# Input combinations by VectorE, the first pair's T2 ahead of other work, and a bias table's way through DRAM moved behind the first layer's weight sums

## The chip, the cores and the metric

The kernel runs on one core of one Trainium2 chip. The core has a TensorE (PE in the profile), a VectorE (DVE), a ScalarE (ACT), a GpSimd (POOL) and a SyncE (SP), each with its own stream of instructions, and 16 DMA engines that all queues share. The metric is the device time of one execution in microseconds, as the median of several runs.

## The reference

What is computed is a small network on 256 tokens of width 1024, in float32: a Conformer convolution block, a differential attention block, each followed by a SwiGLU feed-forward stage and a gated projection, and then a second block with three gated branches. Two pieces of it matter here.

```
def swiglu(x, w_gate, w_up, w_down):                      # once per layer, two layers
    return (jax.nn.silu(x @ w_gate) * (x @ w_up)) @ w_down # 1024 -> 2816 -> 1024

dist = q_pos[:, None] - k_pos[None, :]                     # in the attention of layer 1
bias = jnp.transpose(rel_bias[t5_bucket(dist)], (2, 0, 1))
logits = jnp.einsum('bhcqd,bhckd->bhcqk', q_blk, k) + bias[None, :, None]
logits = jnp.where(dist >= 0, logits, -jnp.inf)
```

The bias depends on the distance of two positions alone, so for each head it is one row of numbers, shifted by one for each query.

## The kernel before

**Precision.** Every float32 product is made of three passes in TensorE's faster float32r format. A value is split into a high part (rounded, written by ACT) and a low part (value minus high part, written by DVE or POOL), and PE runs high x high, high x low and low x high. For weights these are the tiles `w_hi` (L1197) and `w_lo` (L1743 by DVE, L1009 by POOL for a few pieces).

**Weights.** All weights come as 161 pieces of 128 x 2048 numbers (1 MB), in the order in which PE uses them. SP loads them into four buffers (`raw`); a buffer is loaded again when its low part has been written. `w_hi` and `w_lo` have three buffers each, and a buffer is free when PE has used it (`w_used`). ACT's and DVE's `feed` and `ahead` write the high and the low parts in the order of the pieces; between them, in a fixed order of the program, they do everything else.

**Feed-forward stages.** The 2816 hidden columns are eleven steps of 256 (gate and up columns side by side). Steps 0, 1 and 10 are plain; 2 to 9 are taken in four pairs, each with the Strassen-like scheme of seven products in place of eight. With B11, B12, B21, B22 the four blocks of a pair's weights, the products use B11, B22, B21 and the sums T1 = B11 + B12, T2 = T1 + B22, T3 = T2 + B21 and T4 = B12 + B22. T1, T4 and T3 are summed by DMA: a first half is loaded into the tile `sums` and a second half is added to it by an accumulating DMA of POOL's queue, which may only start when the first half has landed. T2 is an addition of DVE (`second_sum`, L1859) of T1 and the buffer of B22; T3 is added onto it in place by the DMA. The order of PE in a pair is B11, T1, T2, B22, a down product, B21, T4, a down product, T3; a down product of an earlier step needs the hidden tile turned (four transposes, L530), and that in turn needs the gate products of that step (`gated`, L1844), which DVE makes from ACT's silu.

**Input combinations.** T1, T2, B22 and T4 are multiplied by four combinations q of the input's quarters. They are the same for all four pairs of a layer, so they are made once, in `first_sums`: POOL makes them from `x_f32` (L1104 to L1107), ACT rounds them to `q_hi` (L1284), at the end of step 0, and POOL writes `q_lo` (L1114). Then ACT goes on to step 1, whose first piece of work is the high part of B11 of pair 0.

**Order around the change.** The order is written out by hand for each engine. On DVE, step 0 is: low parts of pieces 15 and 16 with the two gate products between them; step 1: low part of B11 (piece 17), low part of the turned hidden tile, low part of T1, two gate products, and then T2's sum. On POOL, ahead of the feed-forward stage of layer 0, stand: the write of the bias table to DRAM (L1070), the first half of T1 and, when that has landed, its second half, the two reads of the table from DRAM (L1080, L1082), the row factor of the normalization (`h_factor`, L1089 to L1091), `first_sums`, and then `weight_sums`, which issues the DMAs of all the other sums, each behind the wait for its buffer.

**Bias table.** One row of 384 numbers for each of 8 heads is written 128 times to DRAM (`toep`, 1.5 MB) and read back with a row step of 383, so that each partition gets its row shifted by one (`toep_t`). The first reader is the masking of the logits in layer 1 (L2127), which waits for it.

## Time and profile before

Three runs took 1025.53, 1027.07 and 1027.51 us, median 1027.07. The profiled execution took 1025.2, of which 1023.4 are the span from the first to the last instruction.

| | value |
|---|---|
| span, profiled execution's time, median of three runs | 1023.4, 1025.2, 1027.07 us |
| busy: PE, DVE, ACT, POOL | 1004.1, 730.1, 577.2, 166.1 us |
| PE idle behind DVE's `w_lo` | 3.3 us, 5 times, longest 1.8 |
| PE idle behind DVE's gate products (L1844) | 2.5 us, 2 times, longest 1.3 |
| PE idle behind ACT's copy of T1's product (L1301) | 1.5 us, once |
| ACT idle before `q_hi` (L1284), layer 0 and layer 1 | 5.7 and 2.6 us |
| bytes moved by the 16 DMA engines | 225.23 MB, 220 GB/s over the span |

PE is busy for 98% of the span, so the other engines matter where PE waits for them. A busy share alone doesn't tell that PE runs at full speed: the profile also gives the clock that TensorE was granted, as a share of full speed. In a row of the kind "in order of time" the number in brackets is how long the engine stood idle ahead of that row, and the name behind the arrow is what ended the wait. Several equal instructions in a row are merged, with their count behind an x.

### The profile page before, as it was taken

Reading aid. Unit: us, or ns where it says so; the run is one execution under the profiler, and the core shown is the slowest. Engines: PE = TensorE matmul, PEld = TensorE weight load, DVE = VectorE, ACT = ScalarE, POOL = GpSimd, SP = SyncE. Lnnn points to the kernel's source line nnn. Section 1 sums busy time; section 2 is a strip of 40 time slices with the busy share of each in tenths; the row PEclk is TensorE's granted clock in tenths of the full one; section 3 lists DMA queues with packets and bytes.
Section 4 is the critical chain, followed back from the end, with each engine's and each line's share of the span. In section 5 each row is a group of like instructions: output and inputs, shape, how many; then the busy total and the mean of one; then the engine's idle time right before and its main releaser. Section 6 shows DMA issues by size and latency. Waiting matters only on the chain.

```text
span 1023.4 us, 13573 instructions
## 1 busy us (share of the span) xinstructions
PE 1004.1 (98%) x5398; PEld 845.8 (83%) x5398; DVE 730.1 (71%) x866; ACT 577.2 (56%) x697; POOL 166.1 (16%) x140
## 2 busy tenths in 40 slices
PE   8999989999999999998999999999999999999997
PEld 8967868877888888886888888788888889999886
DVE  6986778779757666768988857676463657777564
ACT  6427466567566668666676647654535453444433
POOL 4991431010020320171110001100000000000000
PEclk9999989999999999999999999999999999999999
DMA  8866899999743632869999864565455345545531
GB/s 320 259 201 123 263 298 336 321 290 313 285 165 128 237 128 84 283 232 245 346 336 342 256 232 172 199 234 196 165 206 202 127 165 208 198 171 172 204 118 42
DMA packets 35422, 225.23 MB, mean 220 GB/s; under 512 B 4248, under 2 KB 6808, under 8 KB 9504
## 3 DMA queue, kind: packets, MB, share of 16 engines
q1 hardware_dynamic: 24480, 171.45, 45.4%
q0 software_dynamic: 7856, 49.73, 19.6%
q10 hardware_dynamic: 3024, 3.18, 1.3%
q8 instruction: 43, 0.70, 0.3%
q14 instruction: 19, 0.16, 0.0%
HBM read 221.14 MB, written 3.21 MB: 219 GB/s over the span
## 4 chain that ended last, share of the span: by engine, by line
PE 76%; DVE 9%; issue 6%; DMA 4%; ACT 3%; POOL 2%; POOLq 0%; DVEq 0%; ACTq 0%
PE bank L393 52%; PE bank L515 9%; DMA arena<-in_ws 4%; DVE bank L2020 4%; PE bank L381 3%; PE bank L380 3%; PE bank L379 3%; DVE w_lo L1743 2%; PE bank L429 2%; PE bank L530 1%; DVE arena L1859 1%; PE bank L621 1%; ACT w_hi L1197 1%; PE bank L782 0%; DMA u_scr<-arena 0%
## 5 line engine op out<-in xcount | busy, mean ns | idle before, releaser
L1743 DVE TENSOR_TENSOR w_lo<-raw,w_hi 128x2048 fp32r<-128x2048 f32 x149 | 350.4, 2359 | 139.0 <-ACT w_hi L1197 135.8
L1197 ACT ACTIVATE w_hi<-raw 128x2048 fp32r<-128x2048 f32 x160 | 306.0, 1914 | 129.4 <-PE bank L393 110.0
L393 PE MATMUL bank<-w_hi,x_hi 128*128 128x512 f32 x544 | 149.5, 397 | 0.2
L393 PE MATMUL bank<-w_hi,x_lo 128*128 128x512 f32 x544 | 145.7, 390 | 0.0
L393 PE MATMUL bank<-w_lo,x_hi 128*128 128x512 f32 x544 | 145.7, 390 | 0.0
L393 PEld LDWEIGHTS bank<-w_hi,x_lo 128*128 128x128 f32 x544 | 102.1, 188 | 21.8
L393 PEld LDWEIGHTS bank<-w_lo,x_hi 128*128 128x128 f32 x544 | 102.1, 188 | 21.4
L393 PEld LDWEIGHTS bank<-w_hi,x_hi 128*128 128x128 f32 x544 | 99.0, 188 | 21.1 <-issue 1.8
L1197 ACT ACTIVATE w_hi<-arena 128x2048 fp32r<-128x2048 f32 x32 | 61.6, 1926 | 58.3 <-DMA arena<-in_ws 30.6
L393 PE MATMUL bank<-w_hi,z_hi 128*128 128x512 f32 x320 | 94.3, 394 | 0.1
L393 PE MATMUL bank<-w_lo,z_hi 128*128 128x512 f32 x320 | 93.4, 391 | 0.2
L393 PE MATMUL bank<-w_hi,z_lo 128*128 128x512 f32 x320 | 92.8, 390 | 0.0
L1743 DVE TENSOR_TENSOR w_lo<-arena,w_hi 128x2048 fp32r<-128x2048 f32 x32 | 72.6, 2285 | 4.0 <-ACT w_hi L1197 4.0
L380 PE MATMUL bank<-x_lo,w_hi 128*128 128x256 f32 x256 | 72.4, 283 | 0.0
L381 PE MATMUL bank<-x_hi,w_lo 128*128 128x256 f32 x256 | 72.4, 283 | 0.0
L379 PE MATMUL bank<-x_hi,w_hi 128*128 128x256 f32 x256 | 72.4, 283 | 0.0
L393 PEld LDWEIGHTS bank<-w_lo,z_hi 128*128 128x128 f32 x320 | 59.8, 188 | 14.1 <-DVE w_lo L1743 1.9
L393 PEld LDWEIGHTS bank<-w_hi,z_lo 128*128 128x128 f32 x320 | 60.1, 188 | 12.8
L393 PEld LDWEIGHTS bank<-w_hi,z_hi 128*128 128x128 f32 x320 | 58.9, 188 | 12.1 <-issue 0.6
L1009 POOL TENSOR_TENSOR w_lo<-raw,w_hi 128x2048 fp32r<-128x2048 f32 x11 | 50.8, 4622 | 108.7 <-ACT w_hi L1197 97.7
L1179 POOL TENSOR_SCALAR st<-st 128x1 f32<-128x1 f32 x2 | 0.5, 225 | 301.9 <-ACT arena L1238 301.9
L379 PEld LDWEIGHTS bank<-x_hi,w_hi 128*128 128x128 f32 x256 | 49.1, 192 | 0.0
(282 smaller groups left out, 1472.4 us busy)
## 6 DMA issues: line engine op xcount, KB each, us to landing
raw<-in_ws SPq DMA_DIRECT2D x160, 1024.0 KB, 5.0
arena<-in_ws POOLq DMA_DIRECT2D x40, 1024.0 KB, 12.8
arena<-u_scr ACTq DMA_DIRECT2D x16, 142.0 KB, 5.1
arena<-in_rows POOLq DMA_DIRECT2D x2, 1024.0 KB, 5.3
toep<-bias_row POOLq DMA_DIRECT2D x1, 1536.0 KB, 34.5
h<-in_x_tok SPq DMA_DIRECT2D x2, 512.0 KB, 4.1
raw<-in_ws SPq DMA_DIRECT2D x2, 512.0 KB, 7.7
arena<-in_rows POOLq DMA_DIRECT2D x2, 512.0 KB, 5.7
```

What stands on the lines that cost most here:

```text
L379: pe.matmul(dst, s_hi, m_hi, start=first, stop=False)
L380: pe.matmul(dst, s_hi, m_lo, start=False, stop=False)
L381: return pe.matmul(dst, s_lo, m_hi, start=False, stop=last)
L393: ins = pe.matmul(dst, tok(a_part, k, t), w_part[:, s, c], start=first and j == 0 and i == 0, stop=last and j == 2 and i == len(ks) - 1)
L429: ins = pe.transpose(banks[b][:, k * P:(k + 1) * P], src[:, k * P:(k + 1) * P], ident[:, :])
L515: ins = pe.matmul(banks[b][:, :], a_part[:, k, :], w_part[:, o % SPLIT, k * 512:(k + 1) * 512], start=start and j == 0 and k == 0, stop=j ...
L530: ins = pe.transpose(banks[t_bank][:, k * SEQ + t * P:k * SEQ + (t + 1) * P], hids[i % 3][:, t, k * P:(k + 1) * P], ident[:, :])
L621: pe.matmul(banks[b][:, 0:P], ones[:, :], ident[:, :], start=True, stop=True)
L1009: pool.tensor_tensor(w_lo[:, g % SPLIT, :], operand(g), w_hi[:, g % SPLIT, :].bitcast(F32), ALU.subtract).then_inc(S("lo_pool"), 1)
L1197: act.activation(w_hi[:, g % SPLIT, :], operand(g), ACT.Copy).then_inc(hi_done, 1)
L1743: dve.tensor_tensor(w_lo[:, g % SPLIT, :], operand(g), w_hi[:, g % SPLIT, :].bitcast(F32), ALU.subtract).then_inc(lo_done, 1)
L2020: ins = dve.scalar_tensor_tensor(out=y_odd[:, f % 2, :] if tap == TAPS - 2 else sums[c], in0=shifted, scalar=w, in1=sums[c], op0=ALU.mult, ...
```

## The change

Three things move. The two steps of the bias table's way through DRAM (write, and two reads) leave POOL's order ahead of layer 0's feed-forward stage; the write now stands behind all of layer 0's weight sums, the reads behind the row factor that follows. The four input combinations and `q_lo` are made by DVE in step 0 of each feed-forward stage, with ACT's `q_hi` ahead of the high part of piece 16 (it was behind the step). And T2's sum for pair 0 stands at the head of step 1 on DVE, ahead of B11's low part.

```diff
--- before.py
+++ after.py
@@ -1064,10 +1064,6 @@
             low(10)
 
 
-            pool.wait_ge(S("bias_row"), 1)
-            pool.wait_ge(S("bias_masked"), 1)
-            pool.wait_ge(S("ld_u0"), 128)
-            pool.dma_start(toep, bias_row[:, :].unsqueeze(1).to_broadcast([HEADS, P, 384])).then_inc(S("toep_out"), 16)
             pool.memset(one_32nd, 1.0 / LANE).then_inc(S("one_32nd"), 1)
             pool.wait_ge(S("y_var"), 2)
             pool.tensor_tensor(st[:, 84:86], st[:, 82:84], st2[:, 56:58], ALU.pow).then_inc(S("y_r"), 1)
@@ -1075,12 +1071,6 @@
             first_part(0)
             biased(1)
             second_part("T1", 0, PAIRS[0])
-            pool.wait_ge(S("h_done"), 4)
-            pool.wait_ge(S("toep_out"), 16)
-            pool.dma_start(toep_t[:, :, 0:SEQ], bass.AP(toep.tensor, P - 1, [[383, P], [P * 384, HEADS], [1, SEQ]])) \
-                .then_inc(S("ld_toep"), 16)
-            pool.dma_start(toep_t[:, :, SEQ:384], bass.AP(toep.tensor, 2 * P - 1, [[383, P], [P * 384, HEADS], [1, P]])) \
-                .then_inc(S("ld_toep"), 16)
 
             def h_factor(m):
 
@@ -1090,28 +1080,14 @@
                 link(pool.tensor_scalar(st2[:, 58:60], st[:, 8:10], 1.0 / D, EPS, ALU.mult, ALU.add))
                 pool.tensor_tensor(st2[:, 2 * m:2 * m + 2], st2[:, 58:60], st2[:, 56:58], ALU.pow).then_inc(S("r_done"), 1)
 
-            def flat4(z):
-                return z.rearrange("p i k c -> p (i k c)")
-
             def first_sums(m):
 
                 layer, p = PAIRED.index(m), PAIRS[0]
-                for n_ in range(2):
-                    for t in range(TT):
-                        freed(pool, ("tr", m, n_, t))
-                a11, a12 = x_f32[:, 0:4, 0:P], x_f32[:, 4:8, 0:P]
-                a21, a22 = x_f32[:, 0:4, P:2 * P], x_f32[:, 4:8, P:2 * P]
-                link(pool.tensor_tensor(q_f32[:, 0, :, :], a21, a22, ALU.subtract))
-                link(pool.tensor_tensor(q_f32[:, 1, :, :], q_f32[:, 0, :, :], a11, ALU.subtract))
-                link(pool.tensor_tensor(q_f32[:, 2, :, :], q_f32[:, 1, :, :], a12, ALU.add))
-                pool.tensor_tensor(q_f32[:, 3, :, :], a11, a21, ALU.subtract).then_inc(S("q_sums"), 1)
                 pool.wait_ge(S("q_sums"), layer + 1)
                 for n_ in range(2):
                     for t in range(TT):
                         pool.wait_ge(*jobs[(m, n_, t)])
                 pool.dma_start(sums[:, 2, :], ws[B12_ROW[layer, p]]).then_inc(S("t4_in"), 16)
-                pool.wait_ge(S("q_hi"), layer + 1)
-                pool.tensor_tensor(flat4(q_lo), flat4(q_f32), flat4(q_hi).bitcast(F32), ALU.subtract).then_inc(S("q_lo"), 1)
                 second_part("T4", layer, p)
 
             def third_sum(layer, p):
@@ -1136,8 +1112,16 @@
             h_factor(0)
             first_sums(0)
             weight_sums(0)
+            pool.wait_ge(S("bias_row"), 1)
+            pool.wait_ge(S("bias_masked"), 1)
+            pool.dma_start(toep, bias_row[:, :].unsqueeze(1).to_broadcast([HEADS, P, 384])).then_inc(S("toep_out"), 16)
             low(G["ple0"] + 1)
             h_factor(1)
+            pool.wait_ge(S("toep_out"), 16)
+            pool.dma_start(toep_t[:, :, 0:SEQ], bass.AP(toep.tensor, P - 1, [[383, P], [P * 384, HEADS], [1, SEQ]])) \
+                .then_inc(S("ld_toep"), 16)
+            pool.dma_start(toep_t[:, :, SEQ:384], bass.AP(toep.tensor, 2 * P - 1, [[383, P], [P * 384, HEADS], [1, P]])) \
+                .then_inc(S("ld_toep"), 16)
             h_factor(2)
             for n_ in range(4):
                 pool.wait_ge(S("qk_ss"), 2 * n_ + 2)
@@ -1278,11 +1262,10 @@
                         bank, _ = take(act, (("gu", layer, i), t))
                         gated(i, t, bank[:, 0:256])
                         if i == 0 and t == 0:
+                            act.wait_ge(S("q_sums"), layer + 1)
+                            act.activation(q_hi.rearrange("p i k c -> p (i k c)"),
+                                           q_f32.rearrange("p i k c -> p (i k c)"), ACT.Copy).then_inc(S("q_hi"), 1)
                             ahead(g + 1)
-                    if i == 0:
-                        act.wait_ge(S("q_sums"), layer + 1)
-                        act.activation(q_hi.rearrange("p i k c -> p (i k c)"), q_f32.rearrange("p i k c -> p (i k c)"),
-                                       ACT.Copy).then_inc(S("q_hi"), 1)
                     behind = BEHIND.get(i, ())
                     for j, k in enumerate(behind):
                         if j + 1 < len(behind):
@@ -1846,6 +1829,21 @@
 
                 left = []
 
+                def flat4(z):
+                    return z.rearrange("p i k c -> p (i k c)")
+
+                def input_sums():
+
+                    for n_ in range(2):
+                        for t in range(TT):
+                            freed(dve, ("tr", m, n_, t))
+                    a11, a12 = x_f32[:, 0:4, 0:P], x_f32[:, 4:8, 0:P]
+                    a21, a22 = x_f32[:, 0:4, P:2 * P], x_f32[:, 4:8, P:2 * P]
+                    link(dve.tensor_tensor(q_f32[:, 0, :, :], a21, a22, ALU.subtract))
+                    link(dve.tensor_tensor(q_f32[:, 1, :, :], q_f32[:, 0, :, :], a11, ALU.subtract))
+                    dve.tensor_tensor(q_f32[:, 2, :, :], q_f32[:, 1, :, :], a12, ALU.add)
+                    dve.tensor_tensor(q_f32[:, 3, :, :], a11, a21, ALU.subtract).then_inc(S("q_sums"), 1)
+
                 def second_sum(p):
 
                     n = pair_no(layer, p)
@@ -1861,6 +1859,12 @@
                 def single(i):
 
                     g = ffn_at(layer, "gu", i, 0)
+                    if i == 0:
+                        feed(g + 1)
+                        input_sums()
+                    if i == 1:
+                        feed(g + 1)
+                        second_sum(PAIRS[0])
                     ahead(g)
                     while left:
                         left.pop()()
@@ -1871,9 +1875,10 @@
                         bank, _ = take(dve, (("gu", layer, i), t))
                         gated(i, t, bank[:, 256:512])
                         if i == 0 and t == 0:
+                            dve.wait_ge(S("q_hi"), layer + 1)
+                            dve.tensor_tensor(flat4(q_lo), flat4(q_f32), flat4(q_hi).bitcast(F32), ALU.subtract) \
+                               .then_inc(S("q_lo"), 1)
                             ahead(g + 1)
-                    if i == 1:
-                        second_sum(PAIRS[0])
                     behind = BEHIND.get(i, ())
                     for j, k in enumerate(behind):
                         if j + 1 < len(behind):
```

DVE in step 0 and the first row of step 1 of layer 0's feed-forward stage, before (L1798 is the low part of the input, L1743 the low parts of pieces 15, 16 and, last, 17, which is B11; L1844 a gate product):

```order
L1798 TENSOR_TENSOR x_lo<-arena,x_hi 128x4x128 x2
L1743 TENSOR_TENSOR w_lo<-raw,w_hi 128x2048
L1844 SCALAR_TENSOR_TENSOR arena<-bank,st,arena 128x256
L1743 TENSOR_TENSOR w_lo<-raw,w_hi 128x2048
L1844 SCALAR_TENSOR_TENSOR arena<-bank,st,arena 128x256
L1743 TENSOR_TENSOR w_lo<-raw,w_hi 128x2048
```

In the changed kernel the same stretch on DVE reads (L1781, L1726 and L1827 are the same three operations; L1842 to L1845 are the combinations, L1879 is `q_lo`, L1857 T2's sum):

```order
L1781 TENSOR_TENSOR x_lo<-arena,x_hi 128x4x128 x2
L1842 TENSOR_TENSOR arena<-arena 128x512
L1843 TENSOR_TENSOR arena<-arena 128x512
L1844 TENSOR_TENSOR arena<-arena 128x512
L1845 TENSOR_TENSOR arena<-arena 128x512
L1726 TENSOR_TENSOR w_lo<-raw,w_hi 128x2048
L1827 SCALAR_TENSOR_TENSOR arena<-bank,st,arena 128x256
L1879 TENSOR_TENSOR q_lo<-arena,q_hi 128x2048
L1726 TENSOR_TENSOR w_lo<-raw,w_hi 128x2048
L1827 SCALAR_TENSOR_TENSOR arena<-bank,st,arena 128x256
L1857 TENSOR_TENSOR arena<-arena,raw 128x2048
L1726 TENSOR_TENSOR w_lo<-raw,w_hi 128x2048
```

Six operations have come in ahead of B11's low part: the four combinations, `q_lo` and T2's sum, which stood three rows behind T1's low part.

POOL from the first half of T1 (L1055) to the second half of T4 (L1049), before; L1046 is the second half of T1, L1089 to L1091 the row factor, L1112 the first half of T4:

```order
L1055 DMA arena<-in_ws 128x2048
L1061 TENSOR_TENSOR h<-h,arena 128x512 x2
L1046 DMA arena<-in_ws 128x2048
L1080 DMA arena<-toep 128x8x256
L1082 DMA arena<-toep 128x8x128
L1089 TENSOR_TENSOR st<-st 128x2
L1090 TENSOR_SCALAR st<-st 128x2
L1091 TENSOR_TENSOR st<-st 128x2
L1104 TENSOR_TENSOR arena<-arena 128x512
L1105 TENSOR_TENSOR arena<-arena 128x512
L1106 TENSOR_TENSOR arena<-arena 128x512
L1107 TENSOR_TENSOR arena<-arena 128x512
```

The same place on POOL in the changed kernel (L1079 to L1081 are the row factor, L1090 the first half of T4):

```order
L1055 DMA arena<-in_ws 128x2048
L1061 TENSOR_TENSOR h<-h,arena 128x512 x2
L1046 DMA arena<-in_ws 128x2048
L1079 TENSOR_TENSOR st<-st 128x2
L1080 TENSOR_SCALAR st<-st 128x2
L1081 TENSOR_TENSOR st<-st 128x2
L1090 DMA arena<-in_ws 128x2048
L1049 DMA arena<-in_ws 128x2048
```

The reads of the table and the combinations are gone from between T1's second half and T4's two halves.

POOL at the end of layer 0's weight sums in the changed kernel (L1096 is the second part of T3, L1117 the table's write, L1009 a low part of a later stage, L1121 and L1123 the table's reads):

```order
L1049 DMA arena<-in_ws 128x2048
L1096 DMA arena<-in_ws 128x2048
L1117 DMA toep<-bias_row 1024x1x384
L1009 TENSOR_TENSOR w_lo<-raw,w_hi 128x2048
L1079 TENSOR_TENSOR st<-st 128x2
L1080 TENSOR_SCALAR st<-st 128x2
L1081 TENSOR_TENSOR st<-st 128x2
L1121 DMA arena<-toep 128x8x256
L1123 DMA arena<-toep 128x8x128
```

Before, nothing stood between L1120 (the same second part of T3) and L1009 here.

## Rows read from the trace of the kernel before

**Rows 1.** PE by time, layer 0, pairs 0 and 1: start, us, engine, line

```profile
133.51 1.07 PE L515 MATMUL bank<-w_hi,x_hi 128*128 128x512 f32 x4
...
137.32 1.97 PE L515 MATMUL bank<-w_lo,x_hi 128*128 128x512 f32 x4 [1.83 <-DVE w_lo L1743]
140.61 1.09 PE L530 MATMUL bank<-ident,arena 128*128 128x128 f32 x4 [1.32 <-DVE arena L1844]
...
157.73 1.07 PE L515 MATMUL bank<-w_hi,x_hi 128*128 128x512 f32 x4
...
171.33 1.07 PE L515 MATMUL bank<-w_hi,x_hi 128*128 128x512 f32 x4
...
174.06 0.60 PE L530 MATMUL bank<-ident,arena 128*128 128x128 f32 x4
...
188.62 1.07 PE L515 MATMUL bank<-w_hi,x_hi 128*128 128x512 f32 x4
```

**Rows 2.** Busy time behind PE's first wait: PEclk, DMA share, GB/s last

```profile
137.30:139.30 2.00, 1.97 (x4) 1.06 (x4) 2.00 (x2) 0.00 (x0) 0.00 (x0) 0.54 0.77 252
```

**Rows 3.** PE in order of time, pair 0 of layer 1

```profile
460.40 1.07 PE L515 MATMUL bank<-w_hi,x_hi 128*128 128x512 f32 x4
...
464.49 0.74 PE L530 MATMUL bank<-ident,arena 128*128 128x128 f32 x4 [1.21 <-DVE arena L1844]
...
469.51 1.17 PE L515 MATMUL bank<-w_hi,q_hi 128*128 128x512 f32 x4 [1.53 <-ACT arena L1301]
...
481.57 1.07 PE L515 MATMUL bank<-w_hi,x_hi 128*128 128x512 f32 x4
```

**Rows 4.** ACT in order of time, layer 0, steps 0 and 1

```profile
111.79 0.18 ACT L1238 ACTIVATION_READ_ACCUMULATOR arena<-h 128x1 f32 x1
...
119.67 0.47 ACT L1261 ACTIVATE arena<-bank,st 128x256 f32<-128x256 f32 x1 [2.21 <-PE bank L393]
...
128.47 1.92 ACT L1284 ACTIVATE q_hi<-arena 128x2048 fp32r<-128x2048 f32 x1 [5.67 <-POOL arena L1107]
```

**Rows 5.** DVE in order of time, layer 0, steps 0 and 1

```profile
115.09 1.29 DVE L1798 TENSOR_TENSOR x_lo<-arena,x_hi 128x512 fp32r<-128x512 f32 x2
119.22 3.39 DVE L1743 TENSOR_TENSOR w_lo<-raw,w_hi 128x2048 fp32r<-128x2048 f32 x1 [2.84 <-POOL st L1091]
...
132.23 5.03 DVE L1743 TENSOR_TENSOR w_lo<-raw,w_hi 128x2048 fp32r<-128x2048 f32 x1 [5.92 <-ACT w_hi L1197]
...
137.79 2.27 DVE L1743 TENSOR_TENSOR w_lo<-arena,w_hi 128x2048 fp32r<-128x2048 f32 x1
```

**Rows 6.** POOL by time: q_lo, and the end of a row factor

```profile
130.49 4.63 POOL L1114 TENSOR_TENSOR q_lo<-arena,q_hi 128x2048 fp32r<-128x2048 f32 x1 [1.09 <-ACT q_hi L1284]
...
302.31 0.72 POOL L1091 TENSOR_TENSOR st<-st 128x2 f32<-128x2 f32 x1
```

**Rows 7.** DMA issues, 76 to 111 us: count, KB, us to landing

```profile
raw<-in_ws SPq DMA_DIRECT2D x4, 1024.0 KB, 16.6
...
arena<-in_ws POOLq DMA_DIRECT2D x1, 1024.0 KB, 21.2
```

**Rows 8.** The page: one group with its idle time, two DMA issues

```profile
L1197 ACT ACTIVATE w_hi<-raw 128x2048 fp32r<-128x2048 f32 x160 | 306.0, 1914 | 129.4 <-PE bank L393 110.0
...
raw<-in_ws SPq DMA_DIRECT2D x160, 1024.0 KB, 5.0
arena<-in_ws POOLq DMA_DIRECT2D x40, 1024.0 KB, 12.8
```

**Rows 9.** The tensor toep: its three DMAs

```profile
DMA to landing us min/median/max: 16.2/21.7/34.5
```

**Rows 10.** Line 2127, the first reader of the bias table

```profile
L2127 DVE CUSTOM_DVE_ANT_0 arena<-bank,arena x32: 285/353/425, 356.7 to 400.8; 128x256 f32<-128x256 f32 x16, 128x128 f32<-128x128 f32 x16
```

**Rows 11.** Busy time, later pairs of both layers: DMA share, GB/s last

```profile
200.00:260.00 60.00, 59.23 (x263) 47.28 (x262) 52.70 (x39) 40.29 (x36) 5.40 (x7) 1.00 1.00 320
480.00:580.00 100.00, 100.00 (x454) 82.85 (x453) 86.10 (x62) 66.24 (x56) 9.65 (x13) 1.00 1.02 326
```

## The prediction

> **What bounds the kernel now.** I read the page first: PE is busy in 1004.1 of 1023.4 us, so a change pays only where PE stands still or runs slowly. Then the busy time of every 10 us: outside the first 90 us and the last 10, two places stand out, 130 to 150 and 460 to 480. PE's rows in order of time show them: both are the first pair of gate-and-up columns of a feed-forward stage (pair 0 of each layer). In layer 0 [rows 1] PE waits 1.83 for the low half of B11's weight, then 1.32 for the hidden tile that it is to turn, and in between runs at half speed: the granted clock reads 0.54 behind the first wait [rows 2]. In layer 1 [rows 3] it waits 1.21 and 1.53 and the passes keep their length.
>
> What the two places cost is read against pair 1, which runs without a wait. From B11 to B21 that pair takes 17.29 (171.33 to 188.62), for 18 passes (four matmuls each) and two groups of four transposes. Its first three passes take 2.73 (to 174.06), so a pass is 0.91, and (17.29 - 16.38) / 2 = 0.46 is left for a group [rows 1]. Pair 0 has one group: it needs 16.38 + 0.46 = 16.84. It takes 157.73 - 133.51 = 24.22 in layer 0, a loss of 7.38, and 481.57 - 460.40 = 21.17 in layer 1, a loss of 4.33 [rows 1, 3].
>
> Who is late there? Everything hangs on the four input combinations q. POOL makes them, ACT gets them at 128.47 after 5.67 of waiting [rows 4], rounds q, and only then starts on B11's weight. B11's low half on DVE then takes 5.03 instead of 2.27 [rows 5], beside POOL's 4.63 of q_lo [rows 6]. T2's sum stands behind B11's and T1's low halves, and ACT cannot start T2's high half before it.
>
> **Part 1: q by VectorE, q_lo by VectorE.** The trace of before has no such operation on DVE. The nearest row is x_lo, the same type and size, two in 1.29 [rows 5]: 0.65 each, some 2.9 for four with three waits between them. The lower end is 2.6; the upper is POOL's way, from 119.2 to 128.4, about 9.2 [rows 4, 5]. I take 2.9, since DVE's own row is nearest. q_lo is a subtraction of 2048 columns like w_lo, 2.27.
>
> The schedule that follows, on layer 0's clock (PE's work up to B11 is untouched): DVE ends its x_lo at 116.38 [rows 5]. The last sum of squares leaves ACT at 111.97 [rows 4]; POOL makes the row factor from it in three operations like the 0.72 of [rows 6], by 114.2. So the factor no longer holds DVE, unless T1's first half, for which POOL waits before it, lands late. Then:
> - DVE: q 116.4 to 119.3; lo of piece 15, 121.5 (3.39 before, beside POOL); gate product (0.47, as the silu of the same size [rows 4]), 122.0.
> - ACT: silu 119.67 to 120.1; q_hi (1.92) to 122.0; hi of piece 16 to 123.9; silu to 124.3; B11's hi to 126.2.
> - DVE: q_lo to 124.3; lo of 16 to 126.6; gate product to 127.0. PE turns that hidden tile at 127.6, six passes and a group (5.92) ahead of 133.51: margin 0.6.
> - DVE: T2's sum to 129.3; B11's lo to 131.6 (PE needs it two passes into B11, at 135.3); hidden low half (0.65) and T1's lo to 134.5; two gate products to 135.4. PE turns that tile at 136.2: margin 0.8.
> - ACT: T2's hi straight behind its second silu, to about 136; DVE's lo of it to 138.3, PE needs it at 141.2.
>
> No wait is left in pair 0. Layer 1 has the same work 326.9 later (460.40 against 133.51). So both losses come back: 7.38 + 4.33 = **11.71**. If the row factor came as late as before (DVE free at 119.2), all would move by 2.8 and PE would lose 2.2 of it in layer 0; if q took 9.2, 6.3 later on DVE, some 5.7 would be lost in each layer and almost nothing would be gained.
>
> **Part 2: T2 ahead.** It is the same 2.27 in another place. What it adds is a wait at a new head of DVE's queue: for T1's sum and B22's weight at 127.0. Behind it stand B11's lo, the hidden low half, T1's lo and both gate products, and PE waits for all of them. T1's second half goes out once the first has landed. Before, the first half took 21.2 behind the bias table's write [rows 7], and POOL, which waits for it, had its row factor only at 119.2 [rows 5]; with three issues and three operations between, it landed near 115. This queue's median is 12.8 [rows 8]. So T1 lands near 128 even if nothing improves, one microsecond after DVE asks, and near 120 if the first half takes 12.8. Cost 0; upper end 0.5 in layer 0, where that microsecond passes the margin of 0.8 by little; nothing is gained beyond part 1.
>
> **Part 3: the bias table.** Its write (34.5 us) and its read (16.2 and 21.7) [rows 9] leave the stretch from 76 to 138 and go behind the last weight sum of layer 0. That is near 235: 171.33 and two pairs of 30.9 make 233.1, T2's low half lies 5 to 9 further in, and 7.4 goes off. Where it was, single weights took 16.6 to land [rows 7] instead of the 5.0 of the page's median [rows 8], and PE did not wait for them. No gain there, then. In the new place no sum stands behind it in POOL's queue, but it runs beside the single weights of the last steps. PE takes a weight in six passes, 5.45; four buffers, each held for landing + 1.92 + 2.27, deliver one every (16.6 + 4.2) / 4 = 5.2. That just holds. ACT's wait for such weights is PE's fault in 110.0 of 129.4 us [rows 8], so there is a lead besides, which I put at 3 us. Cost 0; upper end 3, a landing near 22 over some six weights (26.2 / 4 is 1.1 above 5.45, six times that less the lead). The read is issued behind the row factor at about 303.0 - 7.4 = 295.6 [rows 6], and DVE first reads the table at 356.7 - 7.4 = 349.3 [rows 10]: 53 us for it. Cost 0.
>
> **Sum.** 1023.4 - 11.71 = 1011.7 of span; the profiled execution's 1025.2 becomes 1013.5. That one lies 1.87 below the median of the three timed runs, 1027.07, so I forecast 1027.07 - 11.71 = 1015.36, say **1015.3**, in a range of its own from 1013 to 1018.
>
> **Rivals.**
> - *The DMA cannot follow.* A pair moves ten pieces of 1.05 MB (five weights, five loads into sums), 10.5 MB, in 33 passes and two groups, 30.9 us: 339 GB/s. In both layers the engines read full (share 1.00 and 1.02) at 320 and 326 GB/s [rows 11]. At 326 a pair takes 32.2. So each pair falls 1.3 behind; over three pairs that is 3.9 per layer, and the standstill of pair 0 may be what has hidden it. For it: PE already stands 0.77 of 60 us in layer 0's later pairs [rows 11]. Against: none in layer 1's 100 us, and the table's read no longer fills 116 to 138, and T4's sum no longer waits for POOL's q. One layer's 3.9 gives 1019.2, both 1023.1. By the Trainium skill (DMA: Bandwidth & Descriptors, Specifications) the memory gives one core 358 GB/s; by it a pair's bytes take 29.3 and no lag arises. The rows stand lower.
> - *A new wait for the old.* T1's sum or the row factor comes late enough for DVE's new queue to miss B11's low half and the hidden tiles. If T1 landed at 132.5, DVE's gate products end at 140.9, 4.7 behind PE, and the clock falls as before: layer 0 gains nothing, 1022.7. Against: T1 now goes out sooner, not later.
> - *Slower.* Place: the last pair and the single step behind it in layer 0, where the table's write now runs while the sums still fill the engines. Up to a landing of 17.6 the four buffers keep up (4 x 5.45 - 4.2); above it PE waits for every weight. Over some seven weights, with the lead of 3, a loss of 14 or more needs 2.5 per weight, a landing near 28. At 28: 7 x 2.6 - 3 = 15.2, and the time is 1030.5. For it: beside this write a weight's landing more than tripled [rows 7, 8]. Against: 16.6, and 21.2 for a load queued behind the write itself, and the sums end soon after the write starts. By the Trainium skill (DMA: Bandwidth & Descriptors, Rules for kernel authors) a transfer whose outermost dimension has fewer than 16 entries stays on at most that many of the 16 engines; this write has the 8 heads outermost. By that rule half of the engines carry it all, and whatever is spread over 16 ends with the slow half, in the new place as in the old.
> - *It does nothing:* q was not what pair 0 waited for; 1027. ACT's row at 128.47 speaks against it.
>
> **How the numbers follow.** Forecast 0.72; DMA 0.14; new wait 0.07; slower 0.04; nothing 0.03. The range for 8 in 10 reaches from 1012.8 (forecast and some of layer 0's later 0.77 gone, with a microsecond of spread between runs) over most of the DMA case, to 1021.5. What a measurement here can tell from no change is 0.2%, 2.05 us. Faster by more: 0.72 + 0.14 + some 0.05 of the third = 0.91; within 0.2%: 0.05; slower: 0.04.
>
> **What will show it.** Right: PE runs from B11 to B21 in about 16.8 in both layers with no row of idle time, granted clock 1.00 from 130 to 150; DVE's w_lo of piece 15 and B11 back at 2.3; q's four operations near 0.65. Wrong: idle time on PE released by DVE's w_lo in pairs 1 to 3, with ACT waiting longer for the sums' loads (DMA); DVE idle ahead of T2's sum, released by a DMA (new wait); single weights landing above 17.6 between 240 and 290 and PE idle there (slower).

## The result and the profile after

The changed kernel took 1011.99 us (median of five, 1011.34 to 1014.04), the kernel before 1025.53 (five, 1024.29 to 1027.51): ratio 0.9868, 95% interval 0.9851 to 0.9885. The forecast was 1015.3 with a range from 1012.8 to 1021.5, so the direction was right and the time lies 0.8 below the range. The profiled execution took 1012.41, its span 1010.6 against 1023.4.

Both profiles hold the same 5398 matmuls in the same order, so their starts can be subtracted one from the other; the gain between two matmuls is what the stage between them gave. This table, worked out so from the starts of one profile of each kernel, is the measure for all that follows (us, positive is a gain against the profile of before):

| stage (time in the kernel before) | forecast | measured |
|---|---|---|
| start, to 76.6 | 0 | +0.44 |
| layer 0 to the end of pair 0 (to 157.7, B21; then T4 and T3 to 171.3) | +7.38 | +7.39, then 0.00 |
| pairs 1 to 3 of layer 0 (171.3 to 256) | 0 | **+2.29** |
| last steps of layer 0, beside the table's write (256 to 300) | 0 | **-1.50** |
| 300 to 460 | 0 | +0.01 |
| pair 0 of layer 1 | +4.33 | +4.35 |
| pairs 1 to 3 of layer 1 | 0 | -0.18 |
| sum | 11.71 | 12.80 |

Pair 0 first. PE in order of time, layer 0 (start, us, engine, line, tiles), which answers [rows 1]:

```profile
133.08 1.07 PE L515 MATMUL bank<-w_hi,x_hi 128*128 128x512 f32 x4
133.99 1.07 PE L515 MATMUL bank<-w_hi,x_lo 128*128 128x512 f32 x4
134.90 1.08 PE L515 MATMUL bank<-w_lo,x_hi 128*128 128x512 f32 x4
135.81 0.60 PE L530 MATMUL bank<-ident,arena 128*128 128x128 f32 x4
...
149.90 1.07 PE L515 MATMUL bank<-w_hi,x_hi 128*128 128x512 f32 x4
```

No row carries a bracket with idle time any more, and B11 to B21 takes 149.90 - 133.08 = 16.82; the forecast said 16.84. Layer 1, which answers [rows 3], shows the same from 451.78 to 468.60:

```profile
451.78 1.07 PE L515 MATMUL bank<-w_hi,x_hi 128*128 128x512 f32 x4
...
468.60 1.07 PE L515 MATMUL bank<-w_hi,x_hi 128*128 128x512 f32 x4
```

The granted clock, which had fallen to 0.54 in [rows 2], is 1.00 throughout the pair (busy times of PE, PEld, DVE, ACT, POOL, then clock, DMA share, GB/s):

```profile
133.00:150.00 17.00, 17.00 (x79) 14.05 (x78) 14.16 (x11) 12.29 (x11) 2.29 (x3) 1.00 1.00 310
```

DVE in order of time shows why, answering [rows 5]:

```profile
115.87 0.68 DVE L1842 TENSOR_TENSOR arena<-arena 128x512 f32<-128x512 f32 x1
...
118.53 2.28 DVE L1726 TENSOR_TENSOR w_lo<-raw,w_hi 128x2048 fp32r<-128x2048 f32 x1
...
121.56 2.29 DVE L1879 TENSOR_TENSOR q_lo<-arena,q_hi 128x2048 fp32r<-128x2048 f32 x1 [0.36 <-ACT q_hi L1266]
...
126.37 2.28 DVE L1857 TENSOR_TENSOR arena<-arena,raw 128x2048 f32<-128x2048 f32 x1
128.57 2.29 DVE L1726 TENSOR_TENSOR w_lo<-raw,w_hi 128x2048 fp32r<-128x2048 f32 x1
```

The first operation of q takes 0.68 and starts at 115.87, T2's sum stands at 126.37 with no wait, and B11's low half takes 2.29 instead of 5.03 and is ready at 130.9, four microseconds before PE wants it (134.90).

Now the two rows of the table that were not forecast. On the page, ACT's wait for the summed weights fell from 58.3 to 30.2 us, the part that a DMA ended from 30.6 to 10.4. Before:

```profile
L1197 ACT ACTIVATE w_hi<-arena 128x2048 fp32r<-128x2048 f32 x32 | 61.6, 1926 | 58.3 <-DMA arena<-in_ws 30.6
```

After:

```profile
L1181 ACT ACTIVATE w_hi<-arena 128x2048 fp32r<-128x2048 f32 x32 | 61.6, 1926 | 30.2 <-DMA arena<-in_ws 10.4
...
arena<-in_ws POOLq DMA_DIRECT2D x40, 1024.0 KB, 11.4
...
toep<-bias_row POOLq DMA_DIRECT2D x1, 1536.0 KB, 45.0
```

The sums' loads land in 11.4 instead of 12.8 [rows 8]. The table's write takes 45.0 in its new place instead of 34.5 [rows 9], and the single weights issued from 236 to 262 land in 20.9 beside it (count, KB, median us to landing):

```profile
raw<-in_ws SPq DMA_DIRECT2D x5, 1024.0 KB, 20.9
```

PE waits twice there, which is most of the 1.50 (0.61 and 0.35):

```profile
274.36 0.66 PE L530 MATMUL bank<-ident,arena 128*128 128x128 f32 x4 [0.61 <-DVE z_lo L1820]
280.82 0.73 PE L393 MATMUL bank<-w_hi,z_hi 128*128 128x512 f32 x2 [0.35 <-DVE z_lo L1820]
```

What PE waits for is the low half of the turned hidden tile (`z_lo`). On DVE that stands behind the low half of a single weight, which waits for ACT's high half, and that for the load. For the first of the two waits:

```profile
268.68 1.92 ACT L1181 ACTIVATE w_hi<-raw 128x2048 fp32r<-128x2048 f32 x1 [4.59 <-DMA raw<-in_ws]
...
270.63 2.29 DVE L1726 TENSOR_TENSOR w_lo<-raw,w_hi 128x2048 fp32r<-128x2048 f32 x1 [4.07 <-ACT w_hi L1181]
```

### The profile page after: what moved, and what is told of

The parts are those of the page before. It is cut to its first block, busy times and chain, and to the rows that moved or that the text cites. A ratio compares the mean times of both kernels' runs of the same rounds, so it can differ in the third digit from the quotient of the medians.

```text
span 1010.6 us, 13570 instructions
## 1 busy us (share of the span) xinstructions
PE 998.3 (99%) x5398; PEld 845.0 (84%) x5398; DVE 729.7 (72%) x876; ACT 579.4 (57%) x697; POOL 138.9 (14%) x130
## 3 DMA queue, kind: packets, MB, share of 16 engines
q10 hardware_dynamic: 3024, 3.18, 1.2%
## 4 chain that ended last, share of the span: by engine, by line
PE 88%; DVE 6%; DMA 3%; ACT 2%; issue 1%; POOL 0%; POOLq 0%; ACTq 0%; DVEq 0%
PE bank L393 56%; PE bank L515 15%; PE bank L379 4%; PE bank L380 4%; PE bank L381 4%; DVE bank L2025 4%; PE bank L429 2%; DMA raw<-in_ws 2%; PE bank L530 1%; PE bank L621 1%; DVE w_lo L1726 1%; PE bank L782 0%; DMA u_scr<-arena 0%; ACT x_hi L1208 0%; ACT w_hi L1181 0%
## 5 line engine op out<-in xcount | busy, mean ns | idle before, releaser
L1726 DVE TENSOR_TENSOR w_lo<-raw,w_hi 128x2048 fp32r<-128x2048 f32 x149 | 342.3, 2305 | 140.2 <-ACT w_hi L1181 139.9
L1181 ACT ACTIVATE w_hi<-arena 128x2048 fp32r<-128x2048 f32 x32 | 61.6, 1926 | 30.2 <-DMA arena<-in_ws 10.4
L1726 DVE TENSOR_TENSOR w_lo<-arena,w_hi 128x2048 fp32r<-128x2048 f32 x32 | 72.7, 2286 | 2.3 <-ACT w_hi L1181 2.3
L1009 POOL TENSOR_TENSOR w_lo<-raw,w_hi 128x2048 fp32r<-128x2048 f32 x11 | 50.8, 4620 | 111.3 <-ACT w_hi L1181 100.5
L380 PEld LDWEIGHTS bank<-x_lo,w_hi 128*128 128x128 f32 x256 | 49.1, 192 | 0.0
## 6 DMA issues: line engine op xcount, KB each, us to landing
arena<-in_ws POOLq DMA_DIRECT2D x40, 1024.0 KB, 11.4
```

The source lines that it names most:

```text
L380: pe.matmul(dst, s_hi, m_lo, start=False, stop=False)
L1009: pool.tensor_tensor(w_lo[:, g % SPLIT, :], operand(g), w_hi[:, g % SPLIT, :].bitcast(F32), ALU.subtract).then_inc(S("lo_pool"), 1)
L1181: act.activation(w_hi[:, g % SPLIT, :], operand(g), ACT.Copy).then_inc(hi_done, 1)
L1726: dve.tensor_tensor(w_lo[:, g % SPLIT, :], operand(g), w_hi[:, g % SPLIT, :].bitcast(F32), ALU.subtract).then_inc(lo_done, 1)
```

## The experiments

Eleven runs, each timed 4 to 12 times beside the kernel before; runs 1 to 4, 5 to 7 and 8 to 11 on one chip each. Stage gains against the profile of before, worked out as above:

| kernel | to B21 of pair 0 | T4, T3 of pair 0 | pairs 1-3 | last steps | pair 0, layer 1 | pairs 1-3, layer 1 | ratio (95%) |
|---|---|---|---|---|---|---|---|
| after | 7.39 | 0.00 | 2.29 | -1.50 | 4.35 | -0.18 | 0.9868 (0.9851-0.9885) |
| table back | 4.11 | -7.29 | -1.34 | 0.04 | 4.35 | -1.89 | 0.9984 (0.9975-0.9994) |
| table only | 1.51 | 0.00 | 2.43 | -2.04 | 0.01 | -0.02 | 0.9964 (0.9951-0.9977) |
| T2 behind | 6.09 | 0.00 | 2.19 | -2.34 | 3.04 | -0.18 | 0.9909 (0.9894-0.9923) |
| T2 only | -1.45 | 0.00 | 1.27 | 0.00 | -1.15 | -2.32 | 1.0009 (0.9998-1.0019) |
| q only | 2.87 | -3.13 | -4.31 | 0.00 | 3.04 | -0.18 | 0.9998 (0.9986-1.0010) |
| q by POOL | 3.54 | 0.00 | 1.93 | -2.40 | -2.02 | 0.00 | 0.9962 (0.9948-0.9975) |
| write early | 5.10 | 0.00 | -0.56 | -0.08 | 4.35 | -2.08 | 0.9898 (0.9882-0.9915) |
| 16 rows | 7.44 | 0.00 | 1.60 | 0.05 | 4.38 | -0.67 | 0.9859 (0.9844-0.9874) |
| 16 rows, early | 7.42 | 0.00 | 1.78 | 0.00 | 4.38 | 0.01 | 0.9863 (0.9849-0.9876) |
| after, again | 7.42 | 0.00 | 1.13 | -3.12 | 4.35 | -0.18 | 0.9890 (0.9872-0.9908) |
| 16 rows, early, again | 7.44 | 0.00 | 2.14 | 0.00 | 4.38 | -0.98 | 0.9878 (0.9858-0.9897) |

The column on layer 1's later pairs moves by up to 2.3 between kernels that are the same there, and by 1.0 between two profiles of one kernel ("16 rows, early"), so I take it as scatter and no effect of an edit; the start, left out here, moves by -1.8 to +1.1 likewise. Pairs 1 to 3 of layer 0 scatter too: the kernel after gained 2.29 there in one profile and 1.13 in the other. Two theories stood before the first runs: **A**, the 2.29 of pairs 1 to 3 come from the table's read leaving the DMA queues; **B**, they come from T4's sum going out sooner because q is ready sooner.

**1. Table back.** After, with the table's write and read where they were:

```diff
+            pool.wait_ge(S("ld_u0"), 128)
+            pool.dma_start(toep, ...)            # ahead of the row factors, near 76
...
             second_part("T1", 0, PAIRS[0])
+            pool.wait_ge(S("h_done"), 4)
+            pool.dma_start(toep_t[:, :, 0:SEQ], ...)      # and the second half
...
-            pool.dma_start(toep, ...)            # behind weight_sums(0)
-            pool.dma_start(toep_t[:, :, 0:SEQ], ...)      # behind h_factor(1)
```

> The kernel after, with the bias table's write and read back at their old places in POOL's program; q by VectorE and T2's sum ahead stay. Both theories: the wait that the write causes in its new place (1.46 us of PE between 270 and 285) goes; the row factor is late again (POOL waits for T1's first half behind the write), so VectorE starts q near 119.2 and pair 0 of layer 0 loses about 2.2 again; layer 1's pair 0 keeps its 16.8. Theory A (the 2.29 us that pairs 1 to 3 of layer 0 gained came from the table's 1.5 MB read leaving the DMA queues at 116 to 138): pairs 1 to 3 lose about 2.3 again, in all 1012 - 1.5 + 2.2 + 2.3 = 1015.0. Theory B (they gained because q comes sooner and T4's sum goes out at 119 to 124 instead of 129 to 141): pairs 1 to 3 keep it, 1012.7.

Measured: 1024.18 us (12 runs), ratio 0.9984. Both theories fall short, by 9 us and more: without the table's move, almost nothing is left of the change. POOL in order of time:

```profile
116.05 0.93 POOL L1046 DMA_DIRECT2D arena<-in_ws  x1 [19.97 <-DMA arena<-in_ws]
116.66 1.30 POOL L1080 DMA_DIRECT2D arena<-toep  x1
117.61 1.24 POOL L1082 DMA_DIRECT2D arena<-toep  x1
...
119.44 0.72 POOL L1091 TENSOR_TENSOR st<-st 128x2 f32<-128x2 f32 x1
123.24 0.62 POOL L1100 DMA_DIRECT2D arena<-in_ws  x1 [3.08 <-DVE arena L1847]
143.49 0.89 POOL L1049 DMA_DIRECT2D arena<-in_ws  x1 [19.64 <-DMA arena<-in_ws]
144.09 0.84 POOL L1114 DMA_DIRECT2D arena<-in_ws  x1
144.63 1.19 POOL L1106 DMA_DIRECT2D arena<-in_ws  x1
157.45 0.84 POOL L1046 DMA_DIRECT2D arena<-in_ws  x1 [11.63 <-DMA arena<-in_ws]
```

T4's first half goes out at 123.24, behind the table's read, and POOL waits 19.64 for it; its second half follows at 143.49, and right behind it what stood next in POOL's order: the first half of pair 1's T1 (144.09) and the second half of pair 0's T3 (144.63). In the kernel after T4's two halves stand at 118.91 and 124.33, with a wait of 4.80:

```profile
118.91 0.62 POOL L1090 DMA_DIRECT2D arena<-in_ws  x1 [4.77 <-DVE arena L1845]
124.33 0.88 POOL L1049 DMA_DIRECT2D arena<-in_ws  x1 [4.80 <-DMA arena<-in_ws]
```

While POOL waits, the DMA engines run short of work: from 140 to 146 their share is 0.40 at 116 GB/s, against 0.88 at 231 in the kernel before (in "q only", experiment 8, it is 0.45 at 122). Table back:

```profile
140.00:146.00 6.00, 6.00 (x28) 4.97 (x27) 4.90 (x4) 5.39 (x6) 2.33 (x3) 1.00 0.40 116
```

Before:

```profile
140.00:146.00 6.00, 5.39 (x18) 4.28 (x19) 4.02 (x5) 2.92 (x3) 1.45 (x2) 0.64 0.88 231
```

In table back, ACT gets T4's sum at 152.22, in time for PE, which takes it up at 155.63. What comes late is T3's: its second half, issued at 144.63 behind two other loads of 1 MB on POOL's queue, lands 21.9 later (8.7 in the kernel after, from 138.19; 11.0 in the kernel before, from 147.62):

```profile
152.22 1.92 ACT L1183 ACTIVATE w_hi<-arena 128x2048 fp32r<-128x2048 f32 x1 [4.86 <-DMA arena<-in_ws]
...
166.56 1.91 ACT L1183 ACTIVATE w_hi<-arena 128x2048 fp32r<-128x2048 f32 x1 [10.22 <-DMA arena<-in_ws]
```

PE then waits for T3's high half (T4 is multiplied by q, T3 by the input itself):

```profile
155.63 1.07 PE L515 MATMUL bank<-w_hi,q_hi 128*128 128x512 f32 x4
...
168.52 2.07 PE L515 MATMUL bank<-w_hi,x_hi 128*128 128x512 f32 x4 [4.09 <-ACT w_hi L1183]
```

And behind that wait the granted clock (third number from the end) is 0.50, the lower of its two levels (1.2 of 2.4 GHz):

```profile
168.50:174.50 6.00, 5.98 (x14) 4.68 (x15) 5.53 (x5) 3.35 (x4) 0.00 (x0) 0.50 0.98 339
```

A wait of 4.09 and six microseconds at 0.50, which cost 3.0, make up 7.1 of the 7.29. In the kernel before, T4's halves went out late as well (128.74 and 141.45), but pair 0 itself was 7.4 late, and PE waited for neither T4 nor T3.

**2. Table only.** Before, with the same lines moved to the new places and nothing else.

> The kernel before, with only the bias table's write and read moved to their new places; POOL still makes q and q_lo, T2's sum stands where it stood. The prediction's step said that this move alone brings nothing and costs nothing: 1025.5. Theory A: POOL's row factor comes at 114 instead of 119.2, so q some 4 us sooner, pair 0 of layer 0 gets back about 4 of its 7.4; pairs 1 to 3 gain 2.3; the write costs 1.5 in its new place; layer 1 stays: 1025.5 - 4.8 = 1020.7. Theory B: pairs 1 to 3 gain little, since T4's sum still waits for POOL's q: near 1023.

Measured: 1022.12; ratio 0.9964, between the two theories' times. The prediction's "no gain there" is refuted: moving the table alone gains 0.36%. Pairs 1 to 3 gain 2.43, as theory A has it, although POOL still makes q and T4's first half goes out at 127.71, hardly sooner than before (128.74): B falls as it was put. (T4's second half does go out sooner, at 135.10 instead of 141.45, because the first lands in 7.1 instead of 12.4.) Pair 0 gives less than the 4 of theory A, 1.51. T1's second half goes out at 101.10 instead of 115.08, the row factor is ready at 116.6, and pair 0 gets back 3.05 behind 127, less 1.54 lost up to there; the write costs 2.04 in its new place.

**3. T2 behind.** After, with T2's sum back behind the gate products of step 1:

```diff
-                    if i == 1:
-                        feed(g + 1)
-                        second_sum(PAIRS[0])
                     ahead(g)
...
+                    if i == 1:
+                        second_sum(PAIRS[0])
                     behind = BEHIND.get(i, ())
```

> The kernel after, with VectorE's sum for T2 back behind the two gate products of step 1. My theory: the sum then begins near 134.5 instead of 126.4; B11's low half goes 2.3 sooner, T2's low half ends near 141, just when PE needs it at about 141, and B22's low half behind it comes late by about 1: 1 to 1.5 us per layer, 1012 + 2.5 = 1014.5. Rival: T2's place is worth nothing once q is early, 1012.

Measured: 1016.74; ratio 0.9909. Each pair 0 gives back 1.3 (6.09 against 7.39, 3.04 against 4.35), inside the forecast of 1 to 1.5. The time lies above the forecast of 1014.5; the rest of the difference to 1012 lies in the last steps (0.84 in this profile) and in the runs' spread (1015.28 to 1019.42). So, by the stages, T2's place is worth 2.6 once q is early.

**4. T2 only.** Before, with T2's sum moved ahead and nothing else.

> The kernel before, with VectorE's sum for T2 put ahead of step 1 and nothing else. My theory: the sum is then in front of B11's low half while POOL still makes q and q_lo, and DVE's later work moves back by its 2.3 or more, because it reads B22's weight and T1's sum at the head of the queue: PE waits 2.5 to 5 us longer for B11's low half in each layer, T2's own wait goes: 1026 to 1033, not faster. Rival: T2's high half is what pair 0 waited for, and the move alone gains 2 or more per layer: 1021.

Measured: 1027.17 (12 runs), ratio 1.0009: no change that can be told, at the lower end of my theory, and the rival's 1021 is out. DVE in order of time:

```profile
134.51 2.29 DVE L1859 TENSOR_TENSOR arena<-arena,raw 128x2048 f32<-128x2048 f32 x1 [8.85 <-POOL q_lo L1114]
136.72 2.29 DVE L1743 TENSOR_TENSOR w_lo<-raw,w_hi 128x2048 fp32r<-128x2048 f32 x1
```

T2's sum is written over q's room and so waits for q_lo; ahead of B11's low half it holds that back to 136.72. Part 2 pays only behind part 1.

**5 to 7. The write's rows and its place.** "16 rows" keeps the kernel after and lets the write leave 16 rows of SBUF instead of 8, each head's row twice (for which the small table that the rows are made from is loaded twice, and PE makes 16 rows of it instead of 8); "write early" moves the write alone back to its old place; "16 rows, early" does both:

```diff
-        bias_row = sb("bias_row", [HEADS, 384])
+        bias_row = sb("bias_row", [2 * HEADS, 384])
...
-            pool.dma_start(toep, bias_row[:, :].unsqueeze(1).to_broadcast([HEADS, P, 384]))
+            pool.dma_start(toep.rearrange("h (r p) c -> (h r) p c", r=2),
+                           bias_row[:, :].unsqueeze(1).to_broadcast([2 * HEADS, P // 2, 384]))
```

> The kernel after, with the table's write leaving 16 rows of SBUF instead of 8 (the row of each head stands twice, each copy writes 64 of the head's 128 rows); same bytes, same place. Theory W (the write was confined to the engines that its 8 rows give it, and these were late with their share of the single weights): it lands in about half of its 45 us, the weights of 240 to 276 land in 10 to 14 instead of 20 to 21.7, PE's 1.46 us of waiting between 270 and 285 goes: about 1010.6. Rival (the write costs by its 1.57 MB, wherever they run): weights land in 16 or more for a shorter stretch, PE still waits about 1: 1011.6 to 1012.

> The kernel after, with the table's write back at its old place (near 76) and the read left in the new one. The wait of 1.46 us in layer 0's last steps goes; pairs 1 to 3 keep what they gained, if the read was what cost it there (theory A); T1's first half is behind the write again, the row factor comes at 119 and pair 0 of layer 0 loses about 1 to 2: 1011.5 to 1012.5. If the late row factor were harmless, 1010.5.

> Both: the write from 16 rows and at its old place, the read in the new one. Theory W: between 76 and 94 the queues have room, the write has landed by about 94, T1's first half is not held, and no wait is left in layer 0 behind the first 90 us: about 1010.5, faster than the kernel after. Rival (a write of this size holds T1's first half and the single weights, whichever engines carry it): a late row factor, loss of 1 to 2 in pair 0: 1011.5 to 1012.5.

Measured: 1012.23, 1016.49 and 1012.41, on one chip. Theory W holds for the mechanism. Where the write stands alone, from 81.5 to 87.5, the share of the DMA engines and the rate are in the kernel before:

```profile
81.50:87.50 6.00, 4.89 (x28) 3.71 (x26) 3.02 (x10) 3.76 (x9) 0.72 (x1) 1.00 0.47 49
```

and in "16 rows, early", the same stretch:

```profile
81.50:87.50 6.00, 5.33 (x29) 4.15 (x30) 3.25 (x10) 3.76 (x10) 0.72 (x1) 1.00 1.00 101
```

Half of the engines at 49 GB/s against all of them at 101: by twice the rows the write lands in 19.1 instead of 34.5 ("16 rows, early", DMA issues of 76 to 111):

```profile
toep<-bias_row POOLq DMA_DIRECT2D x1, 1536.0 KB, 19.1
```

In the new place it lands in 28.0 instead of 45.0 ("16 rows", DMA issues of 236 to 262):

```profile
raw<-in_ws SPq DMA_DIRECT2D x6, 1024.0 KB, 13.5
toep<-bias_row POOLq DMA_DIRECT2D x1, 1536.0 KB, 28.0
```

The weights issued beside it (236 to 262, "16 rows") land in 13.5 instead of 20.9, and PE's wait in the last steps is gone (+0.05 for -1.50). The trace agrees with the rule of the Trainium skill (DMA: Bandwidth & Descriptors, Rules for kernel authors) that the prediction cited: eight outermost entries, half of the engines. The time of the whole does not show it: 1012.23, where theory W had 1010.6, against 1011.99 for the kernel after in another measurement; in this profile the start (-1.27) and layer 1 (-0.67) went the other way.

"Write early" missed, on the slow side: the write holds T1's first half, so that the second goes out at 115.73 (98.35 in "16 rows, early", 98.95 after), pair 0 loses 2.3 by the late row factor, where 1 to 2 were expected here and 2.2 in the prediction, and pairs 1 to 3 lose the 2.29 and 0.56 more. So the read alone is not what pairs 1 to 3 pay for; theory A has to take in the write. ACT, on T3's sum of three pairs, shows the pace (write early):

```profile
156.65 1.93 ACT L1182 ACTIVATE w_hi<-arena 128x2048 fp32r<-128x2048 f32 x1 [2.45 <-DMA arena<-in_ws]
...
190.10 1.92 ACT L1182 ACTIVATE w_hi<-arena 128x2048 fp32r<-128x2048 f32 x1 [5.03 <-DMA arena<-in_ws]
...
222.68 1.92 ACT L1182 ACTIVATE w_hi<-arena 128x2048 fp32r<-128x2048 f32 x1 [5.49 <-DMA arena<-in_ws]
```

The three come 33.4 and 32.6 apart, where PE needs 30.9 for a pair: once the sums have no lead left, the DMA sets the pace. In the kernel after, such a wait is first seen at 216.80, 60 us later (in its second profile at 186.31):

```profile
216.80 1.93 ACT L1181 ACTIVATE w_hi<-arena 128x2048 fp32r<-128x2048 f32 x1 [2.88 <-DMA arena<-in_ws]
```

What fits the rows is that the bias table's transfers used up the sums' lead (how far ahead of their use the sums land), in whichever way they came before them. It fits the two kernels with the bias table at its old place and q early as well: up to the end of pair 3 the first three columns add up to -4.52 (table back) and -4.57 (q only), though pair 0 itself differs by 2.9 between them (-3.18 and -0.26): what the one has ahead, the later pairs take back. This is argued from the rows; no run changed the lead alone.

**8 and 9. The missing corners.** "q only" is before with part 1 alone, "q by POOL" is after without part 1.

> The kernel before with part 1 alone: q and q_lo by VectorE; table and T2 at their old places. Theory Q (the table's read stands on POOL's DMA queue in front of T4's first half, so T4's sum lands near 157 whatever makes q; whoever gains in pair 0 waits for it there): pair 0 of layer 0 loses at T4 what q brings, layer 1 gains about 3 (T2 behind costs it 1.3), so 1025.5 - 3 = 1022 to 1024.5. Theory S (the parts add up, as the prediction's sum had it; the table is worth nothing): 11.7 less 2.2 for the late row factor less 2.6 for T2 behind: 1018.5.

> The kernel after with POOL's q and q_lo put back: the table in its new place and T2 ahead stay. Pair 0 waits for q as before, less what the earlier row factor gives (3 us in the kernel with the table alone); T2's sum ahead of step 1 waits for POOL's q_lo in front of B11's low half: with the table alone 1022.1, with T2 ahead as well 1 to 2 us more in each of the two layers, 1023 to 1025. Rival: with the table gone T2 ahead pays, 1019 to 1021.

Measured, on one chip: 1026.32 (12 runs, ratio 0.9998) and 1023.41 (12 runs, 0.9962). Theory S, that the parts add up, would have had 1018.5 and falls; theory Q had the loss in layer 0, but its 1022 to 1024.5 was too low by 1.8. With the table in its old place the early q gains 3.04 in layer 1 and loses 4.57 in layer 0: POOL stands behind T4's first half as in experiment 1 (T4's halves go out at 122.75 and 143.19), PE waits for T3's halves at the end of pair 0, and pairs 1 to 3 lose 4.31. And "q by POOL", in the range expected of it, is no faster than the table's move alone (0.9964): with the other two parts in place the early q is worth 0.9962 against 0.9890 on this chip, so the early q pays only with the move, and the move pays most with the early q. By ratios, the three parts alone give -0.02%, -0.36% and +0.09%, together -1.32%.

**10 and 11. Once more.** The kernel after and "16 rows, early", both unchanged, on the chip of 8 and 9.

> The kernel after once more, for the comparison with the next one and for the spread: 1012.0. If the 0.2 to 2.3 us that pairs 1 to 3 of layer 1 lost in some profiles, where these kernels are the same, is scatter of the memory's rate, this profile may show such a loss too: 1011 to 1014.

> The write from 16 rows at its old place with the read in the new one, once more beside the kernel after: if the 1.4 us that the profiles show between them is real, 1010.6 and 1012.0 here; if it drowns in the spread of layer 1's last pairs, both near 1012.

Measured: 1014.62 (1014.14 to 1017.34; ratio 0.9890, 0.9872 to 0.9908) and 1014.13 (1011.99 to 1017.08; 0.9878, 0.9858 to 0.9897). The same kernel is 2.6 slower here than in the first measurement, 0.6 above what was expected of it. This profile lost 1.75 at the start and 3.12 instead of 1.50 in the last steps, and gained 1.13 instead of 2.29 in pairs 1 to 3. In both profiles of "16 rows, early" PE has no wait in the last steps, where the kernel after lost 1.5 and 3.1; but in time the two cannot be told apart in either measurement, and no version that beats the kernel after is shown.

## Why the prediction was right, and where it was wrong

- **What bounds; the loss of pair 0: right.** 7.38 and 4.33 were forecast, 7.39 and 4.35 came back, with no wait and no slow clock left.
- **Part 1's schedule: right within 1 us.** q's operations 0.68 for 0.65; q_lo 2.29 for 2.27; B11's low half ready at 130.9 for 131.6; the row factor at 114.1 for 114.2. T4 and T3 were left out of this schedule: their sums came in time only because of part 3, so that the 7.38 came back whole is in part luck.
- **Part 2: right that it costs nothing**, though T1 landed long before DVE asked (its second half was issued at 98.95), and not a microsecond after. The T2-behind run shows that its place is worth 2.6; the prediction had booked all of that under part 1.
- **Part 3: the step that failed.** It said "No gain there, then. Cost 0", because PE waited for no single weight beside the old write. That looked at the wrong waiter: PE was not late for these weights, but POOL was, and T1's and T4's sums stood behind the table in its order, with T3's behind them. Measured with both other parts in place, the move is worth 0.9984 against 0.9868 (0.9890 in the second measurement), some 10 to 12 us, nearly the whole of the change; the early q, priced at the whole, is worth almost nothing without it. Since the change contains the move, the sum suffered only from what the zero left out: +2.29 in pairs 1 to 3 (+1.13 in the second profile), and in the new place -1.50 instead of 0 (-3.12 in the second profile, at the upper end of 3), by the mechanism named there, landings near 21 at the single weights.
- **The level: the larger part of the miss.** Of the miss of 3.4 us (from 1015.36), 1.1 is the sum (12.80 for 11.71). The other 2.3 are the base: the forecast subtracted from a median of three, 1027.07, that lay 1.87 above its profiled execution; the profiled execution after lies 0.42 above its median. Longer series have before at 1025.53 to 1026.58. The second measurement of the kernel after, 1014.62, differs from the first by as much as the term at issue, and lies inside the range. Either error alone would have left the first inside it too: 1027.07 - 12.80 = 1014.3, 1025.53 - 11.71 = 1013.8. The lower end was also put lower than its own terms give: 0.77 and a microsecond below 1015.3 is 1013.5, not 1012.8.
- **The rivals.** *The DMA cannot follow*: its pace of 32.2 per pair was right (32.4 in the kernel before, whose ACT starts the same weight of two pairs at 195.40 and 227.83; 32.6 above), but its sign was not: this was already at work in the kernel before, and the change gave it room. *New wait for the old*: not in the kernel after. With the table back the late row factor does make PE wait (1.01 for a hidden tile at 130.39); in T2 only DVE stands idle ahead of T2's sum, but for q_lo and not for T1's sum. *Slower*: the place and the mechanism are seen, landings of 20.9 above the 17.6 from which it was to decide, but over five weights only. *Does nothing*: out.

What stays open: whether T4's half waits 19.6 in table back because it stands behind the read in one queue or because they share the engines. The trace speaks for the queue: a single weight of the same 1 MB that SP issued 1.9 later, at 125.17, landed in 8.9, T4's half in 20.0. But no run here moved the read to another queue. Also open is why layer 1's later pairs lose 0 to 2.3 from execution to execution, and why pairs 1 to 3 of layer 0 gain 1.1 to 2.3 in one and the same kernel.

## What to carry to other kernels

Ask of a transfer that leaves a place who is queued behind it, not only who waits for what it delays beside it: a late load that nobody sees, because the stage is late anyway, becomes the bound as soon as that stage is mended. When several edits go together, cost each on the kernel with the others in place; here each alone was worth less than 0.4%, and the three together 1.1 to 1.3%. And set a forecast against a longer series of before than three runs, or widen it by that spread.

## What was not expected of the hardware

- The write of 8 rows of SBUF, each repeated 128 times, holds half of the DMA engines' share (0.47) at 49 GB/s; 16 rows hold all of it (1.00) at 101. One engine's rate on this write stays about 6 GB/s (an estimate: 49 over the 8 engines that a share of 0.47 of 16 makes, 101 over 16).
- VectorE's 2048-column subtraction takes 2.29 with POOL idle and 3.39 and 5.03 beside POOL's elementwise work [rows 5, 6]; taking q_lo from POOL gave 2.7 of VectorE's time back in one instruction. By the Trainium skill (SBUF — State Buffer, Who interferes with whom) a VectorE instruction with two inputs in SBUF contends with a GpSimd instruction that reads SBUF; these rows agree with it, and the size was more than expected.
- After a wait of PE of 4.09 (table back) the granted clock was 0.50, its lower level, over six microseconds; after one of 1.83 in the kernel before it was 0.54 on average over two [rows 2].
